# Zero products at the start, a new order of low parts, early copies in head 1, and a norm's root in PSUM

**Profiler page.** The page is one execution under the profiler, slowest core; times in us unless marked ns, Lnnn a source line. Parts: engine busy times, 40 slices in busy tenths (PEclk is TensorE's granted clock), DMA queues, the critical chain, the costliest instruction groups (busy, mean ns, idle before and its releaser), DMA issues.

```text
span 1662.7 us, 19485 instructions
## 1 busy us (share of the span) xinstructions
PE 1632.8 (98%) x7184; PEld 1322.8 (80%) x7184; DVE 995.6 (60%) x1204; ACT 812.0 (49%) x1019; POOL 821.4 (49%) x591
## 2 busy tenths in 40 slices
PE   7999999999999999999999999999999999999997
PEld 4777787877778888888888888888888888888885
DVE  6588888988468538426535776666337553255541
ACT  5676666667354334423343332777464443244442
POOL 4454445554745545445475454554493343453524
PEclk9999999999999999999999999999999999999999
DMA  9433333323423332333232232211232131322212
GB/s 350 167 127 124 123 134 126 111 86 133 132 72 94 102 102 89 101 118 99 89 114 77 86 103 72 65 49 52 64 114 76 52 99 54 101 89 64 89 51 76
DMA packets 47038, 167.34 MB, mean 101 GB/s; under 512 B 5216, under 2 KB 5344, under 8 KB 46688
## 3 DMA queue, kind: packets, MB, share of 16 engines
q1 hardware_dynamic: 46944, 166.09, 31.1%
HBM read 163.98 MB, written 2.10 MB: 100 GB/s over the span
## 4 chain that ended last, share of the span: by engine, by line
PE 93%; DVE 4%; ACT 2%; issue 1%; POOL 1%; DMA 0%; POOLq 0%; SPq 0%; ACTq 0%; DVEq 0%
PE lin L699 17%; PE lin L700 17%; PE lin L701 17%; PE big L699 7%; PE big L700 7%; PE big L701 7%; PE big L827 1%; PE m_bo L845 1%; PE m_bo L716 1%; PE m_bo L717 1%; PE m_bo L715 1%; PE big L1135 1%; PE big L1134 1%; PE big L1136 1%; DVE scr L1793 1%
## 5 line engine op out<-in xcount | busy, mean ns | idle before, releaser
L665 POOL TENSOR_TENSOR w_lo<-raw,w_hi 128x512 fp32r<-128x512 f32 x198 | 288.0, 1454 | 589.2 <-ACT w_hi L1173 589.1
L699 PE MATMUL lin<-h_hi,w_hi 128*128 128x512 f32 x904 | 357.8, 396 | 2.6 <-POOL w_lo L668 2.6
L701 PE MATMUL lin<-h_hi,w_lo 128*128 128x512 f32 x904 | 352.1, 390 | 0.0
L700 PE MATMUL lin<-h_lo,w_hi 128*128 128x512 f32 x904 | 352.1, 389 | 0.0
L668 POOL TENSOR_TENSOR w_lo<-raw,w_hi 128x512 fp32r<-128x512 f32 x207 | 307.9, 1488 | 13.9 <-ACT w_hi L1173 13.9
L1173 ACT ACTIVATE w_hi<-raw 128x1024 fp32r<-128x1024 f32 (+1 forms) x207 | 215.4, 1041 | 184.8 <-PE m_bo L717 47.1
L699 PEld LDWEIGHTS lin<-h_hi,w_hi 128*128 128x128 f32 x904 | 169.9, 188 | 40.2 <-POOL w_lo L668 2.9
L700 PEld LDWEIGHTS lin<-h_lo,w_hi 128*128 128x128 f32 x904 | 169.9, 188 | 36.9 <-issue 2.4
L701 PEld LDWEIGHTS lin<-h_hi,w_lo 128*128 128x128 f32 x904 | 169.7, 188 | 35.7
L665 POOL TENSOR_TENSOR qk_hl<-raw,qk_hl 128x512 fp32r<-128x512 f32 x43 | 59.8, 1392 | 129.1 <-ACT qk_hl L1173 129.1
L699 PE MATMUL lin<-y_hi,w_hi 128*128 128x512 f32 x260 | 101.5, 391 | 0.0
(11 more groups left out here) (519 smaller groups left out, 3473.7 us busy)
## 6 DMA issues: line engine op xcount, KB each, us to landing
raw<-weights SPq DMA_DIRECT2D x245, 512.0 KB, 3.5
slab<-ada SPq DMA_DIRECT2D x32, 512.0 KB, 4.4
scr<-ada SPq DMA_DIRECT2D x16, 512.0 KB, 7.7
raw<-weights SPq DMA_DIRECT2D x10, 256.0 KB, 2.9
x<-x_t SPq DMA_DIRECT2D x4, 512.0 KB, 6.5
out_t<-scr SPq DMA_DIRECT2D x8, 256.0 KB, 2.6
raw<-weights SPq DMA_DIRECT2D x4, 448.0 KB, 3.4
rgw<-rg_w SPq DMA_DIRECT2D x1, 1024.0 KB, 5.8
```

The lines of the kernel that those rows point to most:

```text
L665: nc.gpsimd.tensor_tensor(lo[:, 0:4 * P], raw[:, s, 0:4 * P], hi[:, 0:4 * P].bitcast(F32), ALU.subtract).then_inc(w_half, 1)
L699: nc.tensor.matmul(psum_of(n), wh, hi(k), start=(k == 0), stop=False)
L700: nc.tensor.matmul(psum_of(n), wh, lo(k), start=False, stop=False)
L701: last = nc.tensor.matmul(psum_of(n), wl, hi(k), start=False, stop=(k == nk - 1))
```

**Timings so far.**

| what | us |
|---|---|
| median of three runs | 1664.55 |
| the profiled execution, its own time | 1664.76 |
| its span in the profile | 1662.7 |
| TensorE (PE) busy | 1632.8 (98%) |
| VectorE (DVE) busy | 995.6 (60%) |
| ScalarE (ACT) busy | 812.0 (49%) |
| GpSimd (POOL) busy | 821.4 (49%) |
| PE's share of the chain that ended last | 93% |

**Task.**

```python
mod = c @ ada_w[l] + ada_b[l]
sh1, sc1, gt1, sh2, sc2, gt2 = [m[:, None, :] for m in jnp.split(mod, 6, axis=-1)]

h = rmsnorm(x, norm1_g[l]) * (1.0 + sc1) + sh1
p = h @ w_in[l]
xr, yr, q, k, v, ga, gb = jnp.split(p, cuts, axis=-1)

xr = causal_dwconv(xr, conv_w[l], conv_b[l])
y_a = rg_lru(xr, rg_wa[l], rg_ba[l], rg_wx[l], rg_bx[l], rg_lambda[l]) * jax.nn.gelu(yr)

q = head_rmsnorm(q.reshape(b_, s_, ATT_HEADS, HEAD_DIM), q_norm_g[l])
k = head_rmsnorm(k.reshape(b_, s_, ATT_HEADS, HEAD_DIM), k_norm_g[l])
v = v.reshape(b_, s_, ATT_HEADS, HEAD_DIM)
y_b = stick_breaking_attention(q, k, v)

mix = jax.nn.sigmoid(ga) * y_a + jax.nn.sigmoid(gb) * y_b
x = x + gt1 * (mix @ w_out[l])

h2 = rmsnorm(x, norm2_g[l]) * (1.0 + sc2) + sh2
up = causal_dwconv(h2 @ ffn_up[l], ffn_conv_w[l], ffn_conv_b[l])
```

**Modification.** SyncE loads the first quarter of x ahead of `par` and `cst`. TensorE's unread products become 5, 6, 3 and 1 in the first norm (2, 3, 2 and 1 before) and 17 in the second (12 before). GpSimd makes the low parts of the first norm's chunks between the two halves of a weight entry, not ahead of the entry, and `chunk` waits for the half that it reads. In head 0 ScalarE copies q and k of head 1 right after v of head 0. In head 1 it splits weights ahead of the exponential of the shares. The second norm's root is written to PSUM (`m_a`) and read there. In the last head VectorE copies the turned shares ahead of the reciprocal.

```diff
+            load_x(0)
             sp.dma_start(par[:], params).then_inc(par_loaded, 16)
             sp.dma_start(cst[:, 0:NFIRST], consts[:, 0:NFIRST]).then_inc(cst_loaded, 16)
-            for i in range(3):
-                load_x(i)
+            load_x(1)
+            load_x(2)
...
-                if 0 < e <= len(SPLIT_AT):
-                    for k in range(SPLIT_AT[e - 1], SPLIT_AT[e] if e < len(SPLIT_AT) else DK):
-                        pool.wait_ge(h_full, k + 1)
-                        nc.gpsimd.tensor_tensor(h_lo[:, k], tmp[:, k % 4], h_hi[:, k].bitcast(F32), ALU.subtract)\
-                            .then_inc(h_low, 1)
...
                 if w > 4 * P:
                     nc.gpsimd.tensor_tensor(lo[:, 0:4 * P], raw[:, s, 0:4 * P], hi[:, 0:4 * P].bitcast(F32),
                                             ALU.subtract).then_inc(w_half, 1)
+                if e < len(SPLIT_AT):
+                    for k in range(SPLIT_AT[e], SPLIT_AT[e + 1] if e + 1 < len(SPLIT_AT) else DK):
+                        pool.wait_ge(h_full, k + 1)
+                        nc.gpsimd.tensor_tensor(h_lo[:, k], tmp[:, k % 4], h_hi[:, k].bitcast(F32), ALU.subtract)\
+                            .then_inc(h_low, 1)
                 at = 4 * P if w > 4 * P else 0
...
                 if k == 0:
+                    pe.wait_ge(w_half, PACK[n] + 1)
+                if k == 4:
                     pe.wait_ge(w_split, PACK[n] + 1)
...
-            keep_clock(2, lin[:, 0], tmp[:, 3, 0:P], tmp[:, 3])
+            keep_clock(5, lin[:, 0], tmp[:, 3, 0:P], tmp[:, 3])
...
-            keep_clock(3, big[:, 2], c_("ones"), x[:, 0])
+            keep_clock(6, big[:, 2], c_("ones"), x[:, 0])
...
-                    keep_clock(3 - step, big[:, 2], c_("ones"), x[:, 0])
+                    keep_clock(5 - 2 * step, big[:, 2], c_("ones"), x[:, 0])
...
-            keep_clock(12, m_o[:], ones_r[:], y_hi[:, 0])
+            keep_clock(17, m_o[:], ones_r[:], y_hi[:, 0])
...
+                    if h == 0:
+                        for kind, copied in (("q", q_copied), ("k", k_copied)):
+                            n = UNIT[(kind, 1)]
+                            act.wait_ge(unit_done, n + 1)
+                            nc.scalar.activation(A(S1[kind], 1), psum_of(n), ACT.Copy).then_inc(copied, 1)
+                            act.wait_ge(copied, counted(copied))
...
+                if g == 0:
+                    split_ahead(UNIT[("yr", g)])
                 if g >= 0:
                     act.wait_ge(att_t, g + 1)
                     nc.scalar.activation(att_a, att_a, ACT.Exp).then_inc(att_exp, 1)
...
-            norm_root(norm_summed, 1, D)
+            norm_root(norm_summed, 1, D, m_a[:])
...
-            decay(g)
+            decay_begun(g)
             turned_weights(g)
+            decay()
...
-            norm_apply(1, lambda k: sm(A2 + k), shift=lambda k: sm(MOD + 24 + k))
+            norm_apply(1, lambda k: sm(A2 + k), shift=lambda k: sm(MOD + 24 + k), root_at=m_a[:])
```

More of the change, by code:

```diff
@@ L563, in load_weights, with load_x @@
                     .then_inc(raw_loaded[e % NR], 16)
+            def load_x(i):
+                sp.dma_start(x[:, 2 * i:2 * i + 2], x_t[:, 2 * i:2 * i + 2]).then_inc(x_loaded[i], 16)
+            load_x(0)
             sp.dma_start(par[:], params).then_inc(par_loaded, 16)
             sp.dma_start(cst[:, 0:NFIRST], consts[:, 0:NFIRST]).then_inc(cst_loaded, 16)
-            def load_x(i):
-                sp.dma_start(x[:, 2 * i:2 * i + 2], x_t[:, 2 * i:2 * i + 2]).then_inc(x_loaded[i], 16)
-            for i in range(3):
-                load_x(i)
+            load_x(1)
+            load_x(2)
             sp.wait_ge(x_loaded[0], 16)
@@ L1226, in keys @@
                 i = at("k", h)
-                nc.scalar.activation(A(S1["k"], h), i, ACT.Copy).then_inc(k_copied, 1)
-                act.wait_ge(k_copied, counted(k_copied))
+                if h != 1:
+                    nc.scalar.activation(A(S1["k"], h), i, ACT.Copy).then_inc(k_copied, 1)
+                    act.wait_ge(k_copied, counted(k_copied))
                 head_square(2 * h + 2, A(S1["k"], h))
@@ L1289, in _ @@
                     i = at("q", h)
-                    nc.scalar.activation(A(S1["q"], h), i, ACT.Copy).then_inc(q_copied, 1)
-                    act.wait_ge(q_copied, counted(q_copied))
+                    if h != 1:
+                        nc.scalar.activation(A(S1["q"], h), i, ACT.Copy).then_inc(q_copied, 1)
+                        act.wait_ge(q_copied, counted(q_copied))
                     head_square(2 * h + 1, A(S1["q"], h))
@@ L1700, in _, with norm_apply @@
             dve.wait_ge(dve_order, counted(dve_order))
-            def norm_apply(r, gain, shift):
+            def norm_apply(r, gain, shift, root_at=rstd[:]):
                 dve.wait_ge(norm_rooted, r + 1)
@@ L1705, in norm_apply @@
                     if k < DK:
-                        v.scalar_tensor_tensor(out=tmp[:, k % 4], in0=x[:, k], scalar=gain(k), in1=rstd[:],
+                        v.scalar_tensor_tensor(out=tmp[:, k % 4], in0=x[:, k], scalar=gain(k), in1=root_at,
                                                op0=M, op1=M).then_inc(pre_h, 1)
@@ L1820, in convolve, with decay_begun @@
                     dve.wait_ge(signal, counted(signal))
-            def decay(g):
+            def decay_begun(g):
                 dve.wait_ge(tanh_done, g + 1)
@@ L1826, in decay @@
                 dve.wait_ge(decay_done, counted(decay_done))
+            def decay():
                 v.reciprocal(tmp[:, 2], tmp[:, 2]).then_inc(dve_order, 1)
```

**Forecast.** The prediction took TensorE to bound the kernel, so only its idle time and slow stretches could be won. Its terms, 5.3 + 1.8 + 1.4 = 8.5 us, gave 1656 us, range 1652 to 1661.

**Effect.** Run time stayed within half a per cent, down by 0.44%.

The changed kernel takes 1656.75 us (1655.86 to 1657.07, 4 runs) against 1664.51 us, a ratio, estimated over all runs, of 0.9956 with a 95% interval of 0.994 to 0.9972. It is 7.8 us faster by the medians, and the spans of the two profiled executions differ by 7.6 us (1662.7 and 1655.1).

What follows compares the result with a forecast made beforehand.

Steps and rivals of the forecast that it cites:

- Head 1: Scores of head 0: wait and low clock go, 3.6 us; wait for GpSimd's low weights, 1.7 of 2.6; together 5.3 us.
- The next limit: In head 1, VectorE's copies of the turned shares come up next, so 1.7 of the 2.6 us wait counted.
- Second norm: Ahead of the first feed-forward product: gap of 2.2 us, then about seven slow products costing 1.4 us; 1.8 us won.
- The root in PSUM: In the second norm, it may shorten the chain by some tenths of a us.
- First norm: Eight squares could take 6.9 us instead of 10.06, the modulation follows them, ada loads cap the gain; 1.4 us won.
- The first half of the step: In the first norm, squares could take 6.9 us instead of 10.06, starting up to 2 us later unless the clock rises.
- The cap: In the first norm, the loads of ada nearly fill the DMA engines and limit the gain, counted as 1.4 us.
- the way to a slower kernel: Later w_split holds SyncE's queue, modulation waits some 5 us for ada, zero products delay squares by 2; 1668 us; slower 0.03.
- Last head: The order of VectorE's work in the last head is off TensorE's path, so it wins 0.

**Why the prediction was right, and where a step missed.**

The time forecast, 1656 us, is 0.75 us from the measured 1656.75. The sum of 8.5 us met a gain of 7.8, with two terms too large, by 1.2 to 1.7 us together, one of 0.5 to 0.7 us missing, and the largest one right; that the total comes so close is in part luck, since these errors cancel in part.

**Head 1, forecast 5.3 us: right, and the main cause of the measured gain, 5.5 of the 7.6 us between the traces.** TensorE no longer waits 1.8 us for ScalarE's copy of k, and because that gap is closed the scores run at full clock, 2.2 us instead of 4.0. With the early copies alone head 1 was 3.8 us shorter (forecast 3.6), and the kernel took 1661.82 us against 1664.49. With the weights also split ahead of the exponential it was 5.55 us shorter, and the kernel took 1658.86 us. Of the 2.6 us wait for low weights, 1.8 us were won (forecast 1.7). The next limit was the one named: VectorE's copies of the turned shares, for which TensorE now waits 0.5 us.

**Second norm, forecast 1.8 us: the direction was right, the shares were not.** It brought 1.4 us. The step that failed is that the full clock returns the whole 1.4 us that seven slow products had cost. It returned 0.5 us (the stretch from the norm's sum to the end of the first feed-forward pair took 20.28 us before and 19.81 at full clock with the root still in SBUF), because VectorE hands over a chunk only every 1.57 us while the pair's six products for one chunk need 1.4 us at full clock (0.23 us each); TensorE had been catching up anyway. That the five more unread products hold the clock is not shown: with twelve, as before, it fell in three traces and stayed full in a fourth, with both parts of head 1 alone changed, where the stretch took 19.80 us; with seventeen it stayed full in all four. The root in PSUM, put at some tenths, is worth 0.9 us: with the root back in SBUF alone the kernel took 1657.65 us instead of 1656.75. The traces fit an instruction of VectorE with both inputs in SBUF that is held up by one of GpSimd. The Trainium skill, page "SBUF — State Buffer", section "SBUF: two separate sides", says that such a VectorE operation and a GpSimd operation take a shared pair of ports in turns, exclusively; by that rule an input in PSUM frees VectorE. The trace agrees: 2.30 against 1.53 us for two applications.

**First norm, forecast 1.4 us: mis-sized.** It brought 0.1 us between the two profiled executions and 0.6 by the means of three traces each. The first half of the step held: the eight squares that are summed for the norm take 7.66 us instead of 10.06 (6.9 were thought possible), the added products on zeros don't delay them (they start at 7.51 us instead of 8.61), and the modulation starts at 15.16 us instead of 18.68. Then 3.61 us of waits for ada blocks, the rows that the modulation reads, took it back. The cap was foreseen as bandwidth, and that is only part of it. The new order on GpSimd ends weight entry 0 after the first chunk's low part, at 23.5 us. SyncE waits for that before it loads entry 3, and the ada blocks behind it wait too: VectorE waited 1.69 us for one (1.06 and 0.88 in two other traces with this order), and from 24 to 28 us the DMA engines moved 330 to 350 GB/s in these three traces, against 408 to 410 in the other five. With the loads of entries 3 and 4 issued a little later that wait went, the norm's units ended at 56.89 us instead of 58.72, and the kernel took 1655.39 us. With GpSimd's former order alone put back they ended at 57.40 us, and the kernel took 1656.08 us. The prediction named this queue only as the way to a slower kernel, and not as a cost in the likely case. The 1.6 us of waits that remain fit a limit of bandwidth, at 409 to 420 GB/s, and no run tested that. The Trainium skill, page "DMA: Bandwidth & Descriptors", section "Specifications", puts the fabric ceiling of the 16 DMA engines at 435 GB/s; the trace, with 409 to 420 GB/s at a DMA share of 1.02 to 1.04, agrees that little is left.

**Last head, forecast 0: missed.** The step that failed is that its order is off TensorE's path. Before the change TensorE waited 1.5 us there for the shares' copies, behind VectorE's reciprocal of 3.35 us, and the list of waits had that line. After it the wait is gone, but the products that come sooner only meet the next step of VectorE's chain: TensorE now waits 1.0 us for the last chunk of y. Some 0.5 to 0.7 us stay. No run has the new order alone, but eight traces agree: from the scores of head 1 to the second norm's sum, a stretch that holds no other edit, pass 350.34 to 350.39 us in the four with the new order and 350.92 to 351.18 in the four with the old one.

**What to carry to other kernels.**

Where TensorE fills 98% of the span, go through its short list of waits one by one, ask for each which wait ends next behind it, and add the products that run slowly after the gap. Count slow products only if TensorE, and not the engine that feeds it, sets the pace there. A wait in an engine's program holds back every load behind it: before you let a signal come later, look which transfers stand in the queue behind the one that waits for it.

**What the hardware showed that was not expected.**

- The rise of the clock isn't at a fixed time. The same five products on zeros at the start took 5.97, 6.04, 6.69, 6.75 and 7.10 us in five traces with the same code there; the eight squares behind them took 7.66 us each time. With two products on zeros the squares took 10.06, 9.18 and 10.49 us. This alone moves the start of the modulation by 1 to 2 us from run to run. The Trainium skill, page "TensorE: Matmul & The Clock Gate", section "Part 1: The HAM clock gate", says that the moment of the rise varies from run to run; the traces agree.
- A gap doesn't always cost the clock, and the same gap doesn't cost it each time. After a gap of 1.85 us the scores of head 0 ran slowly, but with the early copies alone TensorE stood still for 2.65 us before a weight unit of head 1, and the products after it ran at full speed. Ahead of the first feed-forward product, 2.2 us of idle time behind the same twelve unread products were followed by products 0.43 us apart in three traces (granted clock 0.50 in the kernel before) and 0.23 us apart in a fourth (granted clock 1.00). What sets them apart was not tested.
- Work of GpSimd that was done earlier left VectorE alone. In head 1 all three modulation passes took 2.17 to 2.19 us beside GpSimd's four weight instructions. In the changed kernel two of those four are through by 85.2 us, before the passes begin at 87.1, and two of the three passes take 1.28 us.
